# Lows of v, of gate/up and of norm 1's turned rows in another order, in a hybrid decoder layer

### Which function is being tuned?

```python
q, k, v, qi, ki, wi, gate_b, gate_c, h = split(x @ w_in)         # 1024 rows x 1024, heads 8 x 64
q, k, qi, ki = rope(q), rope(k), rope(qi), rope(ki)
score = sum over 8 index heads of wi * relu(qi . ki) / 8, causal   # a query's score of every key
keys  = top 256 of score                                           # found by a search for the threshold
attn  = softmax(q . k[keys] / 8) @ v[keys]
conv  = gate_b * causal_conv3(gate_c * h)
mixed = concat(rms_norm(attn), rms_norm(conv)) * gain
x1 = layer_norm(ALPHA * x + mixed @ w_out)                         # norm 1
gate, up = split(x1 @ w_gate_up)                                   # 1024 x 2 * 2816
out = layer_norm(ALPHA * x1 + (silu(gate) * up) @ w_down)          # norm 2
```

### Which lines change?

Four things. In the search, the lows after steps 4 and 5 (v's chunks 0 and 2) now come after steps 3 and 4. Before norm 1, VectorE makes one low (gate/up chunk 0), then y_conv and o_ms, and then the low of gate/up chunk 1. For the first two groups of norm 1's turned rows ScalarE writes the high part straight from the turned bank, then x1_turn by a second read of it; TensorE starts their high products on the high part and waits for the low only at the third matmul. For the last two groups VectorE makes x1_turn from the bank, and ScalarE only rounds it.

```diff
--- before.py
+++ after.py
@@ -44,6 +44,7 @@
 ENDS = [slice(0, 512), slice(512, 512 + PW), slice(512 + PW, DM)]
 STORES = [slice(0, 512), slice(512, 768), slice(768, 1024)]
 X1_GROUPS = [(0, 1), (1, 2), (2, 4), (4, 6), (6, 8)]
+X1_DIRECT, X1_ON_ACT = 2, 3
 KI_WI = HD + HEADS
 CHUNK = 1024
 
@@ -387,6 +388,7 @@
         var_ready, root_ready = sem("var_ready"), sem("root_ready")
         z1_ready, z1_turned, x1_made, x1_high, x1_low = (sem("z1_ready"), sem("z1_turned"), sem("x1_made"),
                                                          sem("x1_high"), sem("x1_low"))
+        x1_made_dve = sem("x1_made_dve")
         x1_back, x1_scaled = sem("x1_back"), sem("x1_scaled")
         gu_ready, silu_done, hid_done = sem("gu_ready"), sem("silu_done"), sem("hid_done")
         hid_turned, hid_high, hid_low = sem("hid_turned"), sem("hid_high"), sem("hid_low")
@@ -891,7 +893,8 @@
                         if k == 0:
                             for g in range(len(X1_GROUPS)):
                                 turn_z1(g)
-                        pe.wait_ge(x1_low, 1 + [k < last for _, last in X1_GROUPS].index(True))
+                        ready = 1 + [k < last for _, last in X1_GROUPS].index(True)
+                        pe.wait_ge(*((x1_high, ready) if k < X1_DIRECT else (x1_low, ready)))
                     if j and k == 4:
                         turn_hidden(j - 1)
                     if j == 0 and k == KT - 1:
@@ -902,7 +905,11 @@
                         low_made(pe, c)
                     hi, lo = parts(c)
                     n = slice(k % 2 * 512, k % 2 * 512 + 512)
-                    mm = three(dst, (x1_hi[:, k, :], x1_lo[:, k, :]), (hi[:, n], lo[:, n]), k == 0, k == KT - 1)
+                    pe.matmul(dst, x1_hi[:, k, :], hi[:, n], start=(k == 0), stop=False)
+                    pe.matmul(dst, x1_hi[:, k, :], lo[:, n], start=False, stop=False)
+                    if j == 0 and k < X1_DIRECT:
+                        pe.wait_ge(x1_low, k + 1)
+                    mm = pe.matmul(dst, x1_lo[:, k, :], hi[:, n], start=False, stop=(k == KT - 1))
                     if k % 2 == 1:
                         mm.then_inc(gu_ready if k == KT - 1 else w_used, 1)
 
@@ -1101,12 +1108,21 @@
             act.activation(spare, eps_col, ACT.Silu)
             highs(FIRST_GU + 6)
             for g, (first, last) in enumerate(X1_GROUPS):
-                act.wait_ge(z1_turned, g + 1)
-                for k in range(first, last):
-                    act.activation(x1_turn[:, k, :], z1_turn(g)[:, k - first, :], ACT.Identity,
-                                   scale=norm1[:, k:k + 1], bias=norm1[:, KT + k:KT + k + 1]).then_inc(x1_made, 1)
-                act.wait_ge(x1_made, last)
-                act.activation(x1_hi[:, first:last, :], x1_turn[:, first:last, :], ACT.Copy).then_inc(x1_high, 1)
+                if g < X1_DIRECT:
+                    act.wait_ge(z1_turned, g + 1)
+                    for dst, made in ((x1_hi, x1_high), (x1_turn, x1_made)):
+                        act.activation(dst[:, g, :], z1_turn(g)[:, 0, :], ACT.Identity,
+                                       scale=norm1[:, g:g + 1], bias=norm1[:, KT + g:KT + g + 1]).then_inc(made, 1)
+                elif g < X1_ON_ACT:
+                    act.wait_ge(z1_turned, g + 1)
+                    for k in range(first, last):
+                        act.activation(x1_turn[:, k, :], z1_turn(g)[:, k - first, :], ACT.Identity,
+                                       scale=norm1[:, k:k + 1], bias=norm1[:, KT + k:KT + k + 1]).then_inc(x1_made, 1)
+                    act.wait_ge(x1_made, last)
+                    act.activation(x1_hi[:, first:last, :], x1_turn[:, first:last, :], ACT.Copy).then_inc(x1_high, 1)
+                else:
+                    act.wait_ge(x1_made_dve, g - X1_ON_ACT + 1)
+                    act.activation(x1_hi[:, first:last, :], x1_turn[:, first:last, :], ACT.Copy).then_inc(x1_high, 1)
 
             def scale_x1():
 
@@ -1320,7 +1336,7 @@
 
 
             keys_after = {2: "k3", 6: "k4", 9: "k5", 13: "k6", 17: "k7"}
-            low_after = {1: AT["q", 3], 4: AT["v", 0], 5: AT["v", 2]}
+            low_after = {1: AT["q", 3], 3: AT["v", 0], 4: AT["v", 2]}
             for i in range(1, 32):
                 settle(i)
                 if i in keys_after:
@@ -1393,12 +1409,13 @@
             dve.wait_ge(o_squared, 1)
             link(dve.tensor_tensor(o_square[:, 0:2, :], o_square[:, 0:2, :], o_square[:, 2:4, :], ALU.add))
             dve.tensor_tensor(o_square[:, 0, :], o_square[:, 0, :], o_square[:, 1, :], ALU.add).then_inc(o_folded, 1)
-            lows(FIRST_GU + 2)
-            dve.wait_ge(o_summed, 1)
-            dve.tensor_scalar(o_ms, ps[:, 2, 0:1], 1.0 / AW, EPS, ALU.mult, ALU.add).then_inc(o_mean, 1)
+            lows(FIRST_GU + 1)
             dve.wait_ge(conv_rooted, 1)
             add_conv(0)
             add_conv(1)
+            dve.wait_ge(o_summed, 1)
+            dve.tensor_scalar(o_ms, ps[:, 2, 0:1], 1.0 / AW, EPS, ALU.mult, ALU.add).then_inc(o_mean, 1)
+            lows(FIRST_GU + 2)
             dve.wait_ge(conv_added, 2)
             dve.wait_ge(o_rooted, 1)
 
@@ -1426,9 +1443,20 @@
                 dve.scalar_tensor_tensor(y2[:, cut], y2[:, cut], rstd[:, 1:2], gains[:, 1, cut],
                                          ALU.mult, ALU.add).then_inc(finished, 1)
 
+            def x1_make(g):
+                first, last = X1_GROUPS[g]
+                dve.wait_ge(par_loaded, 32)
+                dve.wait_ge(z1_turned, g + 1)
+                for k in range(first, last):
+                    ins = dve.tensor_scalar(x1_turn[:, k, :], z1_turn(g)[:, k - first, :], norm1[:, k:k + 1],
+                                            norm1[:, KT + k:KT + k + 1], ALU.mult, ALU.add)
+                ins.then_inc(x1_made_dve, 1)
+
             def x1_lower(g):
                 cut = slice(*X1_GROUPS[g])
                 dve.wait_ge(x1_high, g + 1)
+                if g < X1_DIRECT:
+                    dve.wait_ge(x1_made, g + 1)
                 dve.tensor_tensor(x1_lo[:, cut, :], x1_turn[:, cut, :], x1_hi[:, cut, :].bitcast(F32), ALU.subtract
                                   ).then_inc(x1_low, 1)
 
@@ -1444,8 +1472,13 @@
             for first, last in X1_GROUPS:
                 n = slice(first * P, last * P)
                 dve.tensor_scalar(z1[:, n], y[:, n], mv[:, 0:1], rstd[:, 0:1], ALU.subtract, ALU.mult).then_inc(z1_ready, 1)
-            for g in range(len(X1_GROUPS)):
-                x1_lower(g)
+            x1_lower(0)
+            x1_make(3)
+            x1_lower(1)
+            x1_make(4)
+            x1_lower(2)
+            x1_lower(3)
+            x1_lower(4)
 
             def hidden(j):
                 dve.wait_ge(silu_done, j + 1)
```

### What did one profiled run look like?

One profiled execution on the slowest core, in us unless ns is written; L12 is line 12 of the kernel. 1 busy time (PEld: TensorE's weight loads), 2 busy tenths in 40 slices (PEclk: granted clock), 3 DMA queues, 4 the chain that ended last, 5 costly groups with the idle time before them and its releaser, 6 DMA issues.

```text
span 303.3 us, 4397 instructions; the slowest of 8 cores (301.7 to 303.3 us)
## 1 busy us (share of the span) xinstructions
PE 287.1 (95%) x1616; PEld 240.8 (79%) x1616; DVE 248.6 (82%) x371; ACT 175.0 (58%) x253; POOL 99.2 (33%) x88
## 2 busy tenths in 40 slices
PE   8799999999979999999998999989999999999990
PEld 8588997778858888888997888967888888888880
DVE  1557778799999999999946778969998888988946
ACT  3646566664835232433248778288778877777710
POOL 1009019996099916140108894500000000000001
PEclk9799999999998999999999999999999999999996
DMA  5999943304960402980059358999999999999701
GB/s 133 290 297 324 226 122 90 121 3 121 298 205 2 129 9 70 259 297 1 2 144 305 139 149 212 314 318 337 340 333 330 288 352 325 334 335 331 251 0 69
DMA packets 18757, 62.21 MB, mean 205 GB/s; under 512 B 2352, under 2 KB 2864, under 8 KB 18736
## 3 DMA queue, kind: packets, MB, share of 16 engines
q1 hardware_dynamic: 18736, 61.93, 65.5%
HBM read 61.40 MB, written 0.52 MB: 204 GB/s over the span
## 4 chain that ended last, share of the span: by engine, by line
PE 69%; DVE 16%; issue 5%; POOL 3%; DMA 3%; ACT 2%; SPq 0%; DVEq 0%; POOLq 0%; ACTq 0%
PE banks L644 24%; PE banks L597 9%; PE banks L595 9%; PE banks L596 9%; DVE w_lo L461 5%; PE banks L698 5%; DMA raw_b<-xs 3%; PE banks L780 2%; DVE mask L1308 2%; PE banks L641 2%; DVE scores L1295 2%; PE banks L793 2%; PE banks L714 1%; PE banks L718 1%; PE banks L669 1%
## 5 line engine op out<-in xcount | busy, mean ns | idle before, releaser
L644 PE MATMUL banks<-w_hi,x_hi 128*128 128x512 f32 x144 | 58.3, 405 | 4.2 <-DVE w_lo L461 2.1
L644 PE MATMUL banks<-w_hi,x_lo 128*128 128x512 f32 x144 | 58.5, 407 | 0.0
L644 PE MATMUL banks<-w_lo,x_hi 128*128 128x512 f32 x144 | 57.8, 402 | 0.0
L451 ACT ACTIVATE w_hi<-raw 128x1024 fp32r<-128x1024 f32 (+1 forms) x52 | 52.6, 1052 | 7.3 <-PE banks L644 3.3
L461 DVE TENSOR_TENSOR w_lo<-raw,w_hi 128x1024 fp32r<-128x1024 f32 (+1 forms) x40 | 51.2, 1318 | 5.0 <-ACT w_hi L451 4.7
L1308 DVE TENSOR_SCALAR_CACHE_REDUCE mask<-scores,small 128x1024 bf16<-128x1024 f32 x31 | 39.6, 1278 | 1.0
L1167 POOL TENSOR_TENSOR small<-small 128x1 f32<-128x1 f32 x4 | 3.6, 890 | 104.2 <-DVE small L1408 103.0
L644 PEld LDWEIGHTS banks<-w_hi,x_hi 128*128 128x128 f32 x144 | 27.8, 193 | 11.2 <-issue 2.5
L595 PE MATMUL banks<-w_hi,x_hi 128*128 128x512 f32 x88 | 35.7, 406 | 0.3 <-DVE x_lo L1432 0.3
L461 POOL TENSOR_TENSOR w_lo<-raw,w_hi 128x1024 fp32r<-128x1024 f32 x12 | 29.3, 2462 | 20.4 <-ACT w_hi L451 19.3
L597 PE MATMUL banks<-w_hi,x_lo 128*128 128x512 f32 x88 | 34.6, 393 | 0.0
(11 more groups left out here) (179 smaller groups left out, 580.2 us busy)
## 6 DMA issues: line engine op xcount, KB each, us to landing
raw<-wstream SPq DMA_DIRECT2D x58, 512.0 KB, 11.1
raw_b<-wstream SPq DMA_DIRECT2D x20, 512.0 KB, 13.6
raw_s<-wstream SPq DMA_DIRECT2D x16, 512.0 KB, 12.5
raw<-wqi SPq DMA_DIRECT2D x4, 520.0 KB, 18.7
raw<-wstream SPq DMA_DIRECT2D x6, 256.0 KB, 8.1
raw_x<-xs SPq DMA_DIRECT2D x3, 512.0 KB, 15.1
raw_s<-xs SPq DMA_DIRECT2D x2, 512.0 KB, 12.3
gains<-norms SPq DMA_DIRECT2D x2, 512.0 KB, 19.1
```

Source lines behind the costliest of these rows:

```text
L451: act.activation(high, whole, ACT.Copy).then_inc(w_high, 1)
L644: mm = pe.matmul(dst, row, part, start=first, stop=last)
```

### How fast was the old version?

| what | value |
|---|---|
| median of 3 timed runs | 305.52 us (305.23 to 305.54) |
| profiled execution: time, span of its slowest core (core 3) | 305.09 us, 303.3 us |
| spans of cores 0 to 7 | 302.5, 302.1, 302.1, 303.3, 302.8, 302.4, 301.7, 303.2 us |
| busy: PE, DVE, ACT, POOL | 95%, 82%, 58%, 33% |
| chain that ended last, by engine | PE 69%, DVE 16%, issue 5% |
| granted clock, 86 to 95 us, cores 0, 2, 3, 4, 7 | 0.81 |
| granted clock, 86 to 95 us, cores 1, 5, 6 | 1.00 |
| search step (mask, L1308) before v's first low | starts at 84.75 us |
| largest waits of PE in the whole span | 2.1 us for DVE w_lo, 1.5 us for POOL ident, 1.3 us for DVE w_lo |

### Did it help?

Change in run time: -1.2%.

The kernel with the whole change takes 301.88 us (median of 9 runs) beside 305.6 us (median of 10) for the kernel before; the ratio is 0.9877, 95% interval 0.9856 to 0.9897. The time lies in the forecast range of 301.1 to 303.8 us. The profiled execution took 302.36 us, the spans of its cores are 296.5 to 300.3 us.

A forecast was written before the change was run, and what follows sets the result against it. TensorE was taken to bound the kernel nearly everywhere, so changes pay only where it or its chain waits. Terms 1.5 + 1.0 + 0.5 + 0.3 = 3.3 us gave 302.2 us, range 301.1 to 303.8 us.

The forecast's parts named there:

- The wait for v's lows: At v's first projection: first low one search step sooner, done 1.8 us earlier, of which about 1.5 us stay.
- The clock: 86 to 95 us: granted clock 0.81 on five cores costs the slowest about 1 us, expected back; otherwise 303.2 us.
- The search gets no shorter, but the gain passes through, since VectorE idles 5.18 us after it: After the search: its length stays, but VectorE idles 5.18 us for TensorE, so the gain at v passes through.
- y_conv in front of the second gate/up low: Before norm 1: second low runs when GpSimd is done; chain about 0.7 us less, capped at 0.5 us.
- the cap by TensorE's last piece: Before norm 1: TensorE's last piece, at about 194.7, limits y_conv's gain to 0.5 us.
- The turned rows: Norm 1: VectorE and ScalarE free about 1.2 us sooner, removing a 0.3 us wait at the first hidden tile.
- k = 2 waits for its low: Norm 1's turned rows: k = 0 and 1 start earlier, but k = 2 waits for its low at 200.85; nothing gained.
- The way to a slower kernel: Moved lows and x1_make contend, gate/up's k = 2 a microsecond later, clock falls anew: 306.4 us; chance of slower 0.03.

### Why the prediction held, and where its terms were off

**Main cause.** The change is faster because v's first two lows (the subtractions on VectorE that give the low parts of v's weights, without which TensorE can't start v's projection) come one search step sooner. TensorE had stood 2.11 us for the first of them. With the two lows moved alone the kernel took 301.38 us beside 305.08 us; with all of the change but them it took 304.16 us beside 305.44 us. On the timeline they take 2.7 us out of the search stretch (from the search's first count to TensorE's turn of key block 6) where the clock had held, 26.05 to 23.3 us, and 3.9 us on a core where the clock had fallen.

**The wait for v's lows: foreseen as 1.5 us, it was 2.7 us.** The mechanism was right and the size too small, for two reasons. I moved the low by the length of one search step (1.8 us) and kept its length at 2.61 us. But a low of VectorE that starts during a low of GpSimd ends 1.1 us behind it, whenever it started: before, it met the second of GpSimd's two lows (GpSimd's end at 88.03 us, its own at 89.12), now the first (86.62 and 87.71), and took 1.99 us. So, counted from the first count, it was done 2.4 us sooner, and the pause went to nothing, which is 2.3 us from matmul start to matmul start. And I expected the second low at about the moment that TensorE asks for it and took 0.3 us off; it took 1.71 us instead of 2.05 and came in time. Where the clock had held, TensorE had waited 0.2 us for that one too, 0.3 us from start to start, and most of the other 0.4 us is that.

**The clock: foreseen as about 1 us, it was 1.1 us.** Five cores of the kernel before had a granted clock of 0.81 from 86 to 95 us and 27.2 us in the search stretch, three had 1.00 and 26.0 us. With 18 spare turns of the identity in the pause, and nothing else changed, all eight had 1.00 and 26.05 us, and the kernel took 304.16 us beside 305.08 us. The other 2.7 us of a core whose clock fell are thus the waits, not the clock. Over the profiled executions of all kernels tried, the clock fell on 23 of 32 cores where TensorE paused at v and on none of 32 where it did not.

**"The search gets no shorter, but the gain passes through, since VectorE idles 5.18 us after it": only in the main.** The way from the first count to the first masked logits did get shorter, by 1.0 us (79.4 to 78.5 us), as VectorE's two lows took that much less. And the idle time was measured to the point where VectorE itself is needed again, and it wasn't all slack. ScalarE stands between: it needs the masked logits before a conv copy for which GpSimd waits. With v's lows moved alone ScalarE waited 2.5 us for the logits, GpSimd's lows came 0.45 us later against TensorE, VectorE's two lows beside them took 4.28 us instead of 3.83, and the stretch in front of norm 1 (from the attention's squares to the first turn of z) grew from 9.1 to 9.6 us. With v's lows moved and that conv copy put in front of one rounding it was 8.9 to 9.0 us. So 0.5 us of the 2.7 were given back. In the whole change this mostly does not show, as y_conv's new place hides it: the stretch is 8.7 us with v's lows moved and 8.5 us with them put back.

**y_conv in front of the second gate/up low: foreseen as 0.5 us.** Alone it took the stretch in front of norm 1 from 9.1 to 8.5 us, 0.6 us, the cap by TensorE's last piece being the reason that it isn't more (the residual's last piece then waited 0.17 us for TensorE); in the whole change that stretch is 0.4 us shorter than before. Against the forecast the second low did not find GpSimd done, but started in GpSimd's low and ended 1.1 us behind it (2.07 us against 1.22); the gain is that y_conv no longer stands behind it. By the time of the kernel, 304.13 us beside 305.08 us, this part alone would be worth 1 us; the stretches don't bear that out.

**The turned rows: foreseen as 0.3 us, it was 0.2 us.** With k for the eight 128-column pieces of the turned rows: that k = 0 and 1 start sooner brings nothing, as k = 2 waits for its low, was right; but k = 2 came 0.18 us later instead of at the same time (3.69 us behind the first turn of z, 3.51 before), as VectorE made the last group's x1_turn, 0.72 us, ahead of the third group's low. What was gained came at the first hidden tile, as foreseen: its turn had waited 0.2 us for VectorE, and no longer does.

**The sum.** Foreseen 3.3 us. The stretches sum to 4.5 us on a core where the clock had fallen and 3.4 us where it had held. The time fell by 3.7 us. That the forecast of 302.2 us came so close to 301.88 is in part luck. For a core whose clock had fallen, such as the slowest one before, the terms were 1.2 us too small. Against that, in the profiled executions the part of the kernel that nobody changed, up to the search's first count, ended at 74.43 us on the slowest core, 1.0 us later than on the slowest core before, and the part behind the last hidden turn was 0.5 us longer, so the span fell by only 3.0 us. Over the profiled executions of eight kernels that moment lies between 70.0 and 74.4 us, whatever the kernel. Why it moves by that much, and what it does to the medians, is not shown here. Nor do the medians show the smaller parts: with v's two lows moved alone the kernel took 301.38 us, no more than with the whole change, though by the stretches the other parts take off another 1.1 us (214.4 to 213.3).

**The way to a slower kernel**, lows and x1_make contending so that k = 2 comes a microsecond late and the clock falls anew, showed with 0.2 us at k = 2, and the granted clock of the kernel after was 1.00 from 86 to 286 us on all eight cores.

### What carries over to other kernels?

The pause of TensorE here, 2.1 us, cost its length, and, on the cores where the clock fell behind it, about half as much again; filling it with spare turns got the second part back without moving any work. Where VectorE and GpSimd both make lows, see in which of GpSimd's instructions a low starts: it is done 1.1 us behind the end of that one, so a start 1.8 us sooner can bring 2.4 us, or in another place nothing. Where a producer's idle time is to let a gain pass, follow each engine that stands between it and the consumer: slack is that of the first one to wait, not that of the producer. And when single parts are worth half a microsecond each, stretches between fixed events of the timeline, which repeated to 0.1 us over cores and kernels here, tell them apart where times of the whole kernel do not.

### What was not expected of the hardware?

The same low of 128x1024 on VectorE took 1.22 us with GpSimd idle and 1.71, 1.99, 2.05, 2.61 or 3.45 us beside work on GpSimd, and moving its start by 1.8 us changed its length by 0.6 us. One rule covers them all: each ended 1.1 us behind the GpSimd instruction in which it had started (the longest at 191.61 against 190.53 us), as if nearly all of it had been done after that one. When the low was first, it took 1.22 us and GpSimd's took 3.12 us instead of 2.4. The clock is not a matter of the pause alone: with the same pause of about 2.1 us it fell on five, four, seven and seven of eight cores in four executions, and held on the rest. And stretches far from the changes repeated to 0.02 us (80.53 to 80.55 us on all cores before and after), while the opening of the kernel, up to the search's first count, differed by up to 3.4 us between cores of one execution.
